# A decoder step on one core: the sample rows' compressed branch for all pairs at once, value pages a pair ahead, two w_ada steps later

## The chip, the cores and the metric
One core of a Trainium2 chip. The metric is the device time of one execution in microseconds, as the median of several runs. Engines: TensorE (PE; PEld is its weight load), VectorE (DVE), ScalarE (ACT), GpSimd (POOL), SyncE (SP). POOL issues the cache and window transfers, SP the weights and the outputs; both use the same 16 DMA engines.

## The reference
One layer of a decoder for 512 prompt rows and 64 sample rows (8 sequences of 8 new queries, each with 2048 cached positions), width 1024, 8 query heads, 2 key heads of 64:

- `mod = silu(c) @ w_ada + b_ada` gives six shifts, scales and gates; `h = rmsnorm(x) * (1 + scale) + shift`
- one projection `h @ w_in` gives queries, three pairs of keys and values, gates, and the three parts of a gated convolution (`u = cg * hc`, `y = bg * conv3(u)`)
- attention with three branches, gated and added. Compressed: keys and values of 32 positions each are made by a small two-layer net, softmax over them gives `o_cmp`, and the probabilities, summed over overlapping blocks and heads, give the importance of each 64-row block. Selected: the 16 best blocks (`top_k`), softmax over their rows. Window: the last 512 rows.
- `x += g1 * (concat(norm(o), norm(y)) @ w_o)`, then `x += g2 * swiglu(...)`.

For the sample rows the selected branch reads whole cache pages (`cache_k_slc`, `cache_v_slc`), and a mask made from the ranking leaves out the blocks that were not chosen.

## The kernel before
Everything is float32. Large products are split in a high and a low half and done as three products (lines 2444 to 2446). Order of the stages on PE: compressed keys and values of the cache, w_ada group 0, the projection (to 264.6 us), the sample attention (264.6 to 354.7), the prompt attention in steps `s` (to 442.8), w_o, the feed-forward part.

**Order.** Each engine has one instruction list, written by hand, and waits on semaphores. PSUM's eight banks are handed out by `plan_banks` (line 144): keys such as `("S", gp, i)` are laid in a ring over the banks, and `want_free` lets a key start only when the key before it in the same bank has been emptied. So the order of the keys couples PE with the engines that empty them. Keys here: `cv` (convolution part of the projection, group n, column block m, half h), `qT`, `qR`, `kTn` (turned queries and new keys), `kct` (turned compressed keys, four sequences each), `cS`, `cPT`, `imp`, `cO` (compressed scores, turned probabilities, importance, values), `pre`/`cmp` (the small net), `S`, `Sn`, `W`, `PT`, `O` (scores of pages, of new keys, of windows; turned probabilities; values), `ulast` (turned last rows), `yss` (sums of the convolution's squares).

**Weights.** `plan_weights` (line 242) lists the chunks in the order of use; SP loads chunk i into slot i % 4 of `wring` when chunk i - 4 has been read (`load`, line 686). `("ada", g, kk)` is slice kk of 8 of group g of w_ada; `ada_step(g, kk)` on PE (line 2466) reads it. Group 2 (the gates) is read in the sample stage, two steps per pair; group 1 in the prompt's steps listed in `ADA1_AT`. SP's list in the sample stage: two group-2 loads (four before it), wait for the pair's finished rows `o_row`, store them; after the fourth pair it reads the rows back, loads x, and then goes on with group 1 (lines 815 to 849).

**Pages.** The sample rows are done in four pairs of sequences, gp = 0 to 3. `cring` has four slots; key page (gp, b) lies in slot 2 + b and value page (gp, b) in slot b, so each has one buffer. POOL's list (lines 908 to 935) is: keys of pair 0, values of 0, keys of 1, then keys of gp + 1 and values of gp. A key page waits until DVE has turned the page before it (`turn_page`, line 1820), a value page until the values of the pair before are done (`want_filled(("O", gp - 1, 0))`), a window (two transfers of 256 KB) likewise for its own buffer.

**A pair.** PE: scores of the pages (line 2703, 64 instructions), window scores, turned probabilities (`turn_probs`), page values (`page_values`, line 2751, four quarters), values of new rows and of the window. DVE: masks and minima of the scores (line 1912), turned pages and windows of the next pair, heads. ACT: three exponentials, copies of the turned probabilities. Between them, for the next pair: compressed scores on PE, mask on DVE (`cmp_scores`), exponential on ACT, division on DVE (`cmp_probs`), turn on PE, copy on ACT, sums over the four heads of a group on DVE (`cmp_groups`), importance and values on PE (`cmp_values`), then ranking and selection on DVE (`cmp_rank`, `cmp_select`, lines 1805 to 1819: ten instructions, the last writes the mask of the pair into `selb`). For pair 0 this lies beside the last column blocks of the projection. `scores` of pair gp + 1 wait for both of its key pages turned; its masks wait for the last turned probabilities of gp, as they share one buffer.

The loop on PE, lines 2854 to 2896, before the change: `page_values(gp-1, 0..1)`, `cmp_scores(gp+1)`, `ada_step(2, 2gp)`, `window_scores(gp)`, `page_values(gp-1, 2)`, `turn_probs(0..2)`, rest of the values of gp - 1, `turn_probs(2..4)`, window values, `cmp_turn(gp+1)`, `turn_probs(4..6)`, `ada_step(2, 2gp+1)`, `cmp_values(gp+1)`, `scores(gp+1)`. In the last pair the first two prompt steps (s = 0 and 1) and the turned prompt keys and queries are mixed in; s = 2 starts at 354.7.

## Time and profile before
| | us |
|---|---|
| runs, median (lowest to highest) | 904.07 (903.22 to 908.59) |
| the profiled execution | 904.87 |
| its span in the trace | 903.1 |
| busy: PE, DVE, ACT, POOL | 845.4, 623.3, 374.8, 306.5 |
| projection ends, sample stage ends, prompt attention ends | 264.6, 354.7, 442.8 |

Times in the trace count from the start of the span. Busy time of an engine is the time in which it had an instruction; idle time before an instruction is put down to what released it. PEclk is the TensorE clock that was granted, as a share of 2.4 GHz.

### The profile page before, as it was taken

The page shows a single profiled execution, that of the slowest core. Times are in us where ns is not written, and L with a number is a line of the kernel's source. Part 1 is how long each engine was busy: PE and PEld are TensorE (multiplying, and loading weights), DVE is VectorE, ACT ScalarE, POOL GpSimd, SP SyncE. Part 2 cuts the span into 40 slices and gives each one's busy share as a digit, 9 for nine tenths or more (in the row PEclk, how much of TensorE's full clock was granted, in tenths as well). Part 3 has the DMA queues.
Part 4 walks back from the last instruction along what each step waited for, and adds up shares of the span by engine and source line. Part 5 has one row for each costly group of instructions (what it writes and reads, how often), then busy time and mean ns, then how long its engine had stood idle before and what let it go on. Part 6 is the DMA issues. An engine that isn't in the chain of part 4 may idle for free.

```text
span 903.1 us, 17110 instructions
## 1 busy us (share of the span) xinstructions
PE 845.4 (94%) x6685; PEld 722.8 (80%) x6685; DVE 623.3 (69%) x1220; ACT 374.8 (42%) x754; POOL 306.5 (34%) x303
## 2 busy tenths in 40 slices
PE   3879999999986888999999998999999999999998
PEld 2657788999964457667677898999999999888886
DVE  3347873698766665676576899888888888434434
ACT  1332352221236327658824754444444445322321
POOL 6756200000021222536201247777777773000000
PEclk9989999999998899999999999999999999999999
DMA  8999622264479685763002733333333325322201
GB/s 208 327 380 391 243 67 95 71 210 166 152 251 371 237 319 223 233 196 82 27 20 98 209 96 94 94 94 94 95 94 94 95 94 200 115 94 94 76 0 53
DMA packets 89166, 138.88 MB, mean 154 GB/s; under 512 B 9267, under 2 KB 59987, under 8 KB 84798
## 3 DMA queue, kind: packets, MB, share of 16 engines
q1 hardware_dynamic: 74866, 96.26, 33.0%
q0 software_dynamic: 9376, 40.31, 12.3%
q10 hardware_dynamic: 4844, 1.21, 0.7%
q8 instruction: 54, 0.88, 0.4%
q14 instruction: 26, 0.21, 0.1%
HBM read 130.58 MB, written 11.31 MB: 157 GB/s over the span
## 4 chain that ended last, share of the span: by engine, by line
PE 75%; DVE 7%; DMA 5%; POOL 5%; issue 4%; ACT 3%; DVEq 0%; ACTq 0%; POOLq 0%
PE bank L2444 19%; PE bank L2446 18%; PE bank L2445 18%; POOL arena L891 4%; PE bank L2438 3%; DMA arena<-in_cache_v_slc,idx 3%; PE bank L2512 2%; DMA arena<-in_cache_k_cmp,idq 2%; PE bank L2955 2%; PE bank L2454 2%; PE bank L2453 2%; PE bank L2473 2%; PE bank L2808 2%; PE bank L2987 2%; PE bank L2761 1%
## 5 line engine op out<-in xcount | busy, mean ns | idle before, releaser
L2444 PE MATMUL bank<-s,ring_hi 128*128 128x288 f32 x620 | 184.6, 298 | 3.2 <-DVE ring_lo L535 3.2
L2445 PE MATMUL bank<-s,ring_lo 128*128 128x288 f32 x620 | 183.6, 296 | 0.0
L2446 PE MATMUL bank<-s,ring_hi 128*128 128x288 f32 x620 | 183.0, 295 | 0.0
L2444 PEld LDWEIGHTS bank<-s,ring_hi 128*128 128x128 f32 x620 | 116.8, 188 | 3.9 <-DVE ring_lo L535 3.9
L2446 PEld LDWEIGHTS bank<-s,ring_hi 128*128 128x128 f32 x620 | 117.5, 189 | 0.0
L2445 PEld LDWEIGHTS bank<-s,ring_lo 128*128 128x128 f32 x620 | 117.0, 189 | 0.0
L535 DVE TENSOR_TENSOR ring_lo<-mem,ring_hi 128x512 fp32r<-128x512 f32 x84 | 108.2, 1324 | 0.9 <-POOL mem L987 0.5
L535 DVE TENSOR_TENSOR dn_w<-wring,dn_w 128x2048 fp32r<-128x2048 f32 (+1 forms) x11 | 23.1, 2096 | 65.9 <-ACT dn_w L532 65.9
L900 POOL DMA_INDIRECT arena<-in_cache_k_slc,idx x8 | 8.3, 1040 | 162.0 <-PE bank L2446 150.2
L2444 PE MATMUL bank<-dn_w,dn_hi 128*128 128x512 f32 x160 | 62.2, 389 | 0.0
L2445 PE MATMUL bank<-dn_w,dn_lo 128*128 128x512 f32 x160 | 62.2, 389 | 0.0
L2446 PE MATMUL bank<-dn_w,dn_hi 128*128 128x512 f32 x160 | 62.2, 389 | 0.0
L2444 PE MATMUL bank<-hhi,ws 128*128 128x288 f32 x192 | 56.8, 296 | 0.0
L2446 PE MATMUL bank<-h1hi,ws 128*128 128x288 f32 x192 | 56.6, 295 | 0.0
L2445 PE MATMUL bank<-h1hi,ws 128*128 128x288 f32 x192 | 56.5, 294 | 0.0
L532 ACT CAST dn_w<-wring 128x2048 fp32r<-128x2048 f32 (+1 forms) x11 | 19.3, 1757 | 83.0 <-PE bank L2446 83.0
L532 ACT CAST ring_hi<-mem 128x512 fp32r<-128x512 f32 x84 | 49.9, 618 | 6.5 <-POOL mem L979 2.3
L535 DVE TENSOR_TENSOR ring_lo<-wring,ring_hi 128x512 fp32r<-128x512 f32 x71 | 51.7, 734 | 0.5 <-ACT ring_hi L532 0.5
L979 POOL TENSOR_TENSOR mem<-wring 128x512 f32<-128x512 f32 x20 | 26.6, 1332 | 55.9 <-PE bank L2446 32.1
L532 ACT CAST ws<-wring 128x1024 fp32r<-128x1024 f32 (+2 forms) x18 | 21.8, 1247 | 48.4 <-PE bank L2454 27.2
L532 ACT CAST ring_hi<-wring 128x512 fp32r<-128x512 f32 x71 | 39.8, 616 | 0.0
L535 DVE TENSOR_TENSOR ws<-wring,ws 128x1024 fp32r<-128x1024 f32 (+2 forms) x18 | 25.9, 1468 | 18.2 <-ACT ws L532 18.0
(448 smaller groups left out, 2108.7 us busy)
## 6 DMA issues: line engine op xcount, KB each, us to landing
wring<-in_w_gu SPq DMA_DIRECT2D x44, 512.0 KB, 5.1
wring<-in_w_ada SPq DMA_DIRECT2D x16, 1024.0 KB, 12.8
wring<-in_w_in SPq DMA_DIRECT2D x10, 1024.0 KB, 6.4
wring<-in_w_down SPq DMA_DIRECT2D x10, 1024.0 KB, 5.0
wring<-in_w_ada SPq DMA_DIRECT2D x16, 512.0 KB, 6.6
proj<-in_x_prompt SPq DMA_DIRECT2D x4, 512.0 KB, 6.0
mem<-in_state_k_win POOLq DMA_DIRECT2D x8, 256.0 KB
mem<-in_state_v_win POOLq DMA_DIRECT2D x8, 256.0 KB, 8.6
```

The lines of the kernel that those rows point to most:

```text
L532: return copy(dst, src)
L535: return eng.tensor_tensor(dst, src, hi.bitcast(F32), ALU.subtract)
L891: pool.indirect_dma_start(cring[:, slot_of(i), 512 * n:512 * n + 512], None, a[name].rearrange("l n (c i s) k d -> (l n c i) (s k d)", i=4 ...
L979: ins = pool.tensor_tensor(dst, block_of(f, 0), block_of(f, 1), ALU.subtract)
L2438: return pe.transpose(dst, src, ident[0:P, 0:P])
L2444: pe.matmul(dst, sh, ml, start=first and k == 0, stop=False)
L2445: pe.matmul(dst, sl, mh, start=False, stop=False)
L2446: ins = pe.matmul(dst, sh, mh, start=False, stop=last and k == len(pairs) - 1)
L2453: pe.matmul(dst, s, ml, start=first and k == 0, stop=False)
L2454: ins = pe.matmul(dst, s, mh, start=False, stop=last and k == len(pairs) - 1)
L2473: ins = pe.matmul(ps(key)[32 * j:32 * j + 32, :], cT[:, 32 * kk:32 * kk + 32], w[:, j, :], start=kk == 0, stop=kk == 7)
L2512: ins = pe.matmul(dst, w1v[:, u % 2, j].rearrange("p r h -> p (r h)"), x[:, j // 2, j % 2], start=j == 0, stop=j == 7)
```

## The change
All four pairs' compressed branch is done once, under the last column blocks of the projection (group 2 of `cv`): eight compressed score products in the middle of (2, 1, 1), four turns behind (2, 2, 0), importance and values of all pairs after m = 2. DVE's parts stand between its own copies of the projection, the ranking of pairs 0 and 1 ahead of (2, 3, 0) and of pairs 2 and 3 ahead of (2, 3, 1); both turned groups of compressed keys are made after m = 0. The buffers move accordingly (`csb` and `cpg` into `selb`, which the selection overwrites later; `imp4` and two key buffers into free columns).

Value pages of pairs 0 and 2 go to `wring` as two chunks `("vp", gp, b)` between the w_ada chunks, those of pairs 1 and 3 to `cring`. POOL's list is written out anew. Of w_ada group 2 one step per pair stays, four lie in the last pair, and steps 6 and 7 go behind the last window values and to prompt step 2; group 1 starts at step 4. `turn_page` of the next pair is moved ahead of the window masks; `cmp_evac(17)` (copy of the last compressed values of the prompt, key `("cmp", 17)`) from ahead of the page transpose to behind it; the gates' rows are made at step 3 and stored at step 5.

```diff
-ADA1_AT = {2: 0, 3: 1, 5: 2, 6: 3, 8: 4, 9: 5, 11: 6, 13: 7}
+ADA1_AT = {4: 0, 5: 1, 6: 2, 7: 3, 8: 4, 9: 5, 11: 6, 13: 7}
+SAMPLE_LOADS = [[(2, 2)], [(2, 3)], [(2, 4), (2, 5)], [(2, 6), (2, 7), (1, 0), (1, 1)]]
+ADA2_LAST, ADA2_ROWS, GATES_OUT = 2, 3, 5
...
 def plan_weights():
-    c += [(("ada", g, kk), None) for g in (2, 1) for kk in range(8)]
+    for kk in range(8):
+        c.append((("ada", 2, kk), None))
+        if kk in (1, 3):
+            c += [(("vp", kk - 1, b), None) for b in range(2)]
+    c += [(("ada", 1, kk), None) for kk in range(8)]
...
# SP
-                for i in range(done + 6 + 2 * gp, done + 8 + 2 * gp):
-                    load(i)
+                for g, kk in SAMPLE_LOADS[gp]:
+                    load(chunk_of["ada", g, kk])
                 sp.wait_ge(o_row, gp + 1)
...
# POOL
             want_emptied(pool, ("chunks",))
-            pool.wait_ge(turned, 14)
+            pool.wait_ge(turned, 17)
+            value_page(0, 0)
             want_filled(pool, ("cv", 2, 1, 1))
-            key_pages(0)
-            value_pages(0)
-            key_pages(1)
-            for gp in range(1, 4):
-                if gp < 3:
-                    key_pages(gp + 1)
-                value_pages(gp)
+            key_page(0, 0)
+            key_page(0, 1)
+            pool.wait_ge(turned, 18)
+            value_page(0, 1)
+            want_filled(pool, ("cv", 2, 3, 1))
+            window(0, 0)
+            key_page(1, 0)
+            window(0, 1)
+            key_page(1, 1)
+            for b in range(2):
+                value_page(1, b)
+            window(1, 0)
+            key_page(2, 0)
+            key_page(2, 1)
+            window(2, 0)
+            key_page(3, 0)
+            want_filled(pool, ("O", 0, 0))
+            for b in range(2):
+                value_page(2, b)
+            window(1, 1)
+            key_page(3, 1)
+            window(3, 0)
+            want_filled(pool, ("O", 1, 0))
+            for b in range(2):
+                value_page(3, b)
+            window(2, 1)
+            window(3, 1)
...
# DVE, between its copies of cv (2, m, h)
+                    if (m, h) == (1, 1):
+                        cmp_scores()
+                    if (m, h) == (2, 0):
+                        cmp_probs()
+                    if (m, h) == (2, 1):
+                        cmp_groups()
+                    if (m, h) == (3, 0):
+                        cmp_importance()
+                        for gp in range(2):
+                            cmp_rank(gp)
+                            cmp_select(gp)
+                    if (m, h) == (3, 1):
+                        for gp in range(2, 4):
+                            cmp_rank(gp)
+                            cmp_select(gp)
+                        dve.wait_ge(y_square, 3)
+                        sum_squares(1)
...
-            cmp_evac(17)
             turn_page(0, 1)
...
-            cmp_importance(0)
-            cmp_rank(0)
-            cmp_select(0)
             dve.wait_ge(y_square, 4)
-            sum_squares(1)
...
             dve.wait_ge(y_summed, 3)
+            cmp_evac(17)
             turn_window(0)
...
                 if more:
-                    cmp_scores(gp + 1)
+                    turn_page(gp + 1, 0)
                 for i in range(4):
                     window_scores(gp, i)
...
                 if more:
-                    turn_page(gp + 1, 0)
-                    cmp_probs(gp + 1)
                     turn_page(gp + 1, 1)
-                    cmp_groups(gp + 1)
+                    turn_window(gp + 1)
...
# PE
+            ada_step(2, 0)
+            turn_last_rows()
             for i in range(4):
                 want_emptied(pe, ("qR", i))
             scores(0)
-            turn_blocks(1)
-            turn_last_rows()
+            for gp in range(3):
                 if gp:
                     page_values(gp - 1, 0)
                     page_values(gp - 1, 1)
                 window_scores(gp)
                 if gp:
                     page_values(gp - 1, 2)
+                    page_values(gp - 1, 3)
+                    new_values(gp - 1, 0)
+                turn_probs(gp, 0, 2)
+                if gp:
+                    window_values(gp - 1)
+                turn_probs(gp, 2, 4)
+                if gp == 0:
+                    sum_conv()
+                turn_probs(gp, 4, 6)
+                ada_step(2, gp + 1)
+                scores(gp + 1)
+                if gp == 2:
+                    turn_blocks(2)
+            page_values(2, 0)
+            page_values(2, 1)
+            ada_step(2, 4)
+            window_scores(3)
+            page_values(2, 2)
+            page_values(2, 3)
+            new_values(2, 0)
+            window_values(2)
+            turn_prompt_keys()
+            turn_probs(3, 0, 4)
+            turn_prompt_queries(0)
+            ada_step(2, 5)
+            turn_probs(3, 4, 6)
+            prompt_cmp_products(0)
+            page_values(3, 0)
+            page_values(3, 1)
+            prompt_scores(0)
+            page_values(3, 2)
+            page_values(3, 3)
+            new_values(3, 0)
+            turn_prompt_queries(1)
+            prompt_scores(1)
+            window_values(3)
+            ada_step(2, 6)
...
+                if s == ADA2_LAST:
+                    ada_step(2, 7)
```

## Rows read from the trace of the kernel before
**Rows 1.** The page's part 2, busy tenths in 40 slices of the span
```profile
PE   3879999999986888999999998999999999999998
```

**Rows 2.** By stretch: length, busy time (instructions) by engine, PEclk, DMA share, GB/s
```profile
270.80:288.00 17.20, 14.03 (x197) 7.71 (x197) 12.62 (x45) 12.02 (x27) 3.27 (x5) 0.80 0.98 382
288.00:309.40 21.40, 15.58 (x365) 8.91 (x361) 14.61 (x56) 7.15 (x16) 7.43 (x10) 0.84 0.55 205
309.40:327.40 18.00, 14.70 (x362) 8.47 (x362) 13.37 (x47) 7.44 (x18) 3.15 (x4) 0.91 1.00 397
327.40:354.70 27.30, 21.46 (x544) 17.06 (x544) 13.78 (x66) 11.39 (x33) 3.69 (x5) 0.87 0.73 288
264.60:354.70 90.10, 69.64 (x1536) 43.35 (x1532) 60.22 (x225) 40.51 (x100) 22.84 (x29) 0.85 0.80 311
```

**Rows 3.** TensorE's waits, 264.6 to 354.7: total us, times, longest us
```profile
PE bank L2761 <- DMA arena<-in_cache_v_slc,idx: 5.7, 3, 2.7
...
PE bank L2761 <- issue: 3.7, 1, 3.7
PE bank L2713 <- DVE mem L1528: 1.8, 1, 1.8
```

**Rows 4.** Lines and shapes, 264.6 to 354.7: busy us, mean ns, idle
```profile
L2624 PE MATMUL bank<-mem,uvT 128*64 128x127 f32 x12 | 2.1, 447 | 0.0
...
L2639 PE MATMUL bank<-cst,uvT 127*128 127x32 f32 x6 | 1.2, 282 | 1.2 <-DVE uvT L1797 1.2
...
L2438 PE MATMUL bank<-cst,uvT 128*127 128x128 f32 x3 | 1.1, 367 | 1.7 <-DVE uvT L1792 1.7
```

**Rows 5.** VectorE in order of time, 263 to 274: start, us, instruction
```profile
266.30 0.19 DVE L1809 MAX8 eight<-imps 128x8 f32<-128x30 f32 x1
...
267.68 0.31 DVE L1817 COPY selb<-sel 128x128 f32<-128x128 f32 x1
```

**Rows 6.** Cache pages issued by POOL (L900), 290 to 352
```profile
DMA to landing us min/median/max: 8.9/11.1/14.9
```

**Rows 7.** VectorE in order of time, 236.6 to 242
```profile
239.43 1.92 DVE L1778 COPY uvT<-bank 64x64 f32<-64x64 f32 x8
```

**Rows 8.** Instructions by line and shape, 264.6 to 354.7, VectorE
```profile
L1912 DVE CUSTOM_DVE_ANT_1 arena<-bank,selb 128x512 f32<-128x512 f32 x16 | 10.1, 685 | 0.1
...
L1829 DVE STREAM_TRANSPOSE hbuf<-arena 128x2048 f32<-128x2048 f32 x4 | 9.2, 2301 | 0.7 <-DMA arena<-in_cache_k_slc,idx 0.7
...
L1838 DVE STREAM_TRANSPOSE arena<-mem 128x1024 f32<-128x1024 f32 x4 | 5.0, 1245 | 0.1
```

**Rows 9.** Instructions by line, ScalarE, 282 to 287
```profile
L1086 ACT ACT_TABLE_LOAD x1 | 1.3, 1283 | 0.0
...
L1253 ACT ACTIVATE mem<-bank,epst 128x288 f32<-128x288 f32 x2 | 0.9, 486 | 0.0
```

**Rows 10.** W_ada loads of SP (L718), 264 to 354.7
```profile
DMA to landing us min/median/max: 6.5/8.2/10.3
```

**Rows 11.** TensorE in order of time, 378.9 to 381.1
```profile
380.04 1.07 PE L2473 MATMUL bank<-wring,cT 128*32 128x512 f32 x8
```

**Rows 12.** SP in order of time, 362 to 392
```profile
370.08 11.42 SPq L718 DMA_DIRECT2D wring<-in_w_ada  x4
```

**Rows 13.** W_ada loads of SP (L718), 369 to 383
```profile
DMA to landing us min/median/max: 11.9/12.8/13.7
```

**Rows 14.** By stretch, columns as in rows 2
```profile
267.60:277.80 10.20, 8.85 (x122) 3.68 (x118) 6.78 (x25) 4.16 (x11) 3.89 (x5) 0.50 1.00 415
...
291.40:298.30 6.90, 5.50 (x121) 2.69 (x121) 1.27 (x11) 2.42 (x6) 0.00 (x0) 0.51 0.20 77
...
349.30:352.80 3.50, 3.50 (x115) 3.17 (x105) 0.50 (x1) 0.40 (x3) 0.00 (x0) 0.53 0.51 198
```

**Rows 15.** By stretch, line 2713 alone: PE, PEld, PEclk, DMA, GB/s
```profile
266.40:269.62 3.22, 3.20 (x64) 0.89 (x64) 0.68 0.87 321
304.58:306.95 2.37, 2.35 (x64) 0.83 (x64) 1.00 1.00 373
```

More of the change, by code:

```diff
@@ L455, in decoder_kernel @@
         win_loaded = [sem(f"win_loaded{i}") for i in range(2)]
+        values_loaded = [sem(f"values_loaded{i}") for i in range(2)]
         gates_out, gates_in, gates_back = sem("gates_out"), sem("gates_in"), sem("gates_back")
@@ L800, in _ @@
                 bias(piece)
-            for i in range(done + 2, done + 6):
-                load(i)
+            for kk in range(2):
+                load(chunk_of["ada", 2, kk])
             sp.wait_ge(nrm_done, 11)
@@ L832, in x1_store @@
                 sp.dma_start(x1_rows[128 * t:128 * t + TM[t], :], xin[t][0:TM[t], :]).then_inc(x1_first_out if t < 2 else x1_out, 16)
-            for i in range(done + 14, g0 + 1):
+            for i in range(chunk_of["ada", 1, 2], g0 + 1):
                 load(i)
@@ L1228, in _ @@
                 more = gp < 3
-                if not more:
-                    prompt_keys_high()
-                    queries_high(0)
                 act.wait_ge(s_min, 2 * gp + 1)
@@ L1235, in _ @@
                                    accum_out=small[:, col:col + 1]).then_inc(s_exp, 1)
-                if more:
-                    cmp_exp(gp + 1)
+                if not more:
+                    prompt_keys_high()
                 act.wait_ge(s_min, 2 * gp + 2)
@@ L1240, in _ @@
                 for i in range(6):
-                    if i == 4 and more:
-                        cmp_turned(gp + 1)
+                    if i == 4 and not more:
+                        queries_high(0)
                     want_filled(act, ("PT", gp, i))
@@ L2035, in _ @@
                 link(dve.reciprocal(small[:, 116:118], small[:, 114:116]))
+                if not more:
+                    queries_low(0)
+                    cmp_masked(0)
+                    cmp_shifted()
             def inverse_sums(s):
@@ new lines, in cmp_values @@
+            def cmp_values():
+                key = ("imp",)
+                want_free(pe, key)
+                pe.wait_ge(c_group, 1)
+                for gp in range(4):
+                    ins = pe.matmul(ps(key)[:, 32 * gp:32 * gp + 32], cpx[:, 128 * gp:128 * gp + 128], cst[0:NC, C_OVL:C_OVL + 32],
+                                    start=True, stop=True)
+                fills(ins, key)
+                key = ("cO",)
+                want_free(pe, key)
+                want_emptied(pe, ("cPT",))
+                for gp in range(4):
+                    for j in range(4):
+                        c = 128 * gp + 32 * j
+                        ins = pe.matmul(ps(key)[32 * j:32 * j + 32, 64 * gp:64 * gp + 64], ctb[:, c:c + 32],
+                                        vcm[0:NC, 2 * gp + j // 2, 64 * (j % 2):64 * (j % 2) + 64], start=True, stop=True)
@@ L2657, in _ @@
                         want_free(pe, key)
-                        fills(products(ps(key)[:, 0:HALF], [((wv[0][:, k, f:f + 128], wv[1][:, k, f:f + 128]),
-                                                             (h1hi[k][:, cols], h1lo[k][:, cols])) for k in range(8)],
-                                       True, True), key)
+                        pairs = [((wv[0][:, k, f:f + 128], wv[1][:, k, f:f + 128]), (h1hi[k][:, cols], h1lo[k][:, cols]))
+                                 for k in range(8)]
+                        products(ps(key)[:, 0:HALF], pairs[0:4], True, False)
+                        if (n, m, h) == (2, 1, 1):
+                            cmp_scores()
+                        fills(products(ps(key)[:, 0:HALF], pairs[4:8], False, True), key)
+                        if (n, m, h) == (2, 2, 0):
+                            cmp_turn()
                     if n == 2:
@@ L2756, in page_values @@
                     want_free(pe, key)
-                vv = [cache(pe, 18 + 4 * gp + b) for b in range(2)]
+                vv = [value_rows(pe, gp, b) for b in range(2)]
                 for s in range(4 * q, 4 * q + 4):
@@ L2848, in _ @@
             scores(0)
-            turn_blocks(1)
-            turn_last_rows()
-            for gp in range(4):
-                more = gp < 3
+            for gp in range(3):
                 if gp:
@@ L2855, in _ @@
                     page_values(gp - 1, 1)
-                if more:
-                    if gp == 1:
-                        want_emptied(pe, ("kct", 1))
-                    cmp_scores(gp + 1)
-                ada_step(2, 2 * gp)
                 window_scores(gp)
```

283 lines of the change are left out of this document (120 added, 163 removed).

## The prediction

> **What bounds the kernel now.** I read the page's slices first: TensorE is the bound nearly everywhere, and the slices of 248 to 361 us are the long dent behind the start of the kernel [rows 1]. The table by stage shows that dent as the sample attention, 264.6 to 354.7: PE is busy 69.6 of 90.1 us and DVE 60.2, so PE stands 20.5 us idle, and nobody is full [rows 2]. The list of waits says for whom: value pages 5.7 us in three waits, and 3.7 put down to "issue" at the same product line [rows 3]; I take this one for a value page too, since the other operand had been copied long before. POOL issues the value pages of a pair only when the values of the pair before are done. The other waits, about 11 us, are the compressed branch and DVE: per pair its four small steps pass from PE to DVE and ACT and back, between the pair's own softmax steps. So the stage is bound by a chain that goes round once a pair. I measure it from first masked score to first masked score on DVE (T0 to T3): 270.8, 288.0, 309.4, 327.4, and the first full prompt step at 354.7, that is 17.2, 21.4, 18.0 and 27.3 us [rows 2].
>
> **What the change takes out of the chain.** The three pairs' compressed products (scores, importance, values and turns, four groups, the first 2.1 and the last 1.1 us) are 5.6 us of PE time in the stage [rows 4], and each pair's ranking and selection 1.7 us on DVE, MAX8 at 266.30 to the end of the copy at 267.99 [rows 5]. All value waits (9.4 us) go: the pages of a pair are issued when the values two pairs back are done, a whole period (over 12 us) ahead, against landings of 8.9 to 14.9 us [rows 6].
>
> **What it costs at the front.** The PE work is not gone; it lies under the projection, which PE bounds too, so there it is paid in full. DVE's serial work starts from the product group (2,2,1), in before filled at 253.2. Ahead of it now stand: four more key turns (0.6), three more pairs of scores (1.1), four turns of probabilities (1.05), and a new wait: with one more bank key the group (2,1,0) takes the bank of the first query turn, which DVE empties only in its copies from 239.43 on [rows 7], 1.3 us after PE is there. Together 4.1 us. Then DVE ranks all four pairs in a row, ahead of the first key page and the first masks: three more rounds, 4.9 us. `cmp_evac(17)` was moved behind all of it, and the first turn of last rows uses that bank, so the first scores can't run beside DVE as before (they were done at 269.6, a microsecond before DVE came): 2.0 more. Probabilities and groups left this place: 1.3 back. T0 = 270.8 + 4.1 + 4.9 + 2.0 - 1.3 = 280.5, 9.7 late. Bounds: 7 (a round hidden in the 1.3 us for which DVE waited there, and scores at full clock) and 12 (scores and turns at the lower clock).
>
> **The periods.** First pair: four masks at 0.61 pitch, two for the new keys and the minimum, 3.0; the page transpose that now stands ahead of the window masks, 2.3 [rows 8]; window masks and minimum 1.0; exponential 0.8; six copies to SBUF 3.0; then ACT's table load 1.3, root 0.3 and the two convolution sums 0.9, whose banks the next scores need [rows 9]; scores to their first full block 1.6. Sum 14.2, so T1 = 294.7 (before: 288.0). Second: DVE alone sets it: 3.0 + two page transposes 4.6 + window masks 1.0 + window transpose 1.2 + heads 0.95 + the prompt's key norm 1.5 + sums 0.35 = 12.6, T2 = 307.3. PE's work of a pair fits under it: the stage's 69.6 less 5.6, less about 11 for turns and scores of the prompt, the convolution and the first keys, less two w_ada steps 2.1, less some 8 that the lower clock added, over four: about 10.8. Third: the same without the norm, 11.1, plus a wait. Key page 3,1 has one buffer, freed at about 303.4; it queues on POOL behind two value pages and a window, 305.1, and lands 10 us later (between 8.9 and 14.9 [rows 6]), 1.6 later than DVE comes. T3 = 320.0 (before: 327.4).
>
> The Trainium skill (DMA: Bandwidth & Descriptors, "Anatomy of one DMA — SWDGE (gpsimd) path") gives a transfer from that queue as about 2.0 us plus its bytes over 436 GB/s, 4.4 us for a page by estimate; the landings above are two and three times that, with other transfers under way. By the rule there would be no wait for the key page, and the sum would come out 1.6 us smaller.
>
> **The queues.** The first pair's value pages go out on POOL from 239 on, around the key pages; SP loads two w_ada steps fewer there, so the same bytes land before 258, and DMA then rests until the windows: nothing. SP takes the w_ada loads one by one between its waits for a pair's rows: (2,2) goes when (2,0) is read and (2,3) behind the first rows at 305.3, read at about 304 and 316: in time by 5 us or more. Each is two transfers of 0.5 MB on a queue of its own, so nothing of POOL stands behind them.
>
> **The tail.** `ada_step(2, 4)` stands ahead of the last window scores. SP issues its weights only after the second pair's rows (heads done at 319.4 plus the store, so 320.0), and in this stage such a load took 6.5 to 10.3 us [rows 10]; I take 7.0, near the low end, since the value pages ahead of it are landing out by then: 327.0. PE has 1.2 us of value products to fill that. Then comes what PE did in the old tail, 21.5 us busy [rows 2], plus one w_ada step, 1.1 [rows 11], less those value products and about 1.3 that the lower clock had added there: 20.1 in a row. End 347.1 against 354.7: 7.6 us gained. Without that wait the end would be 342.5.
>
> **In the prompt.** Of the two w_ada steps moved back one stands at the end of the stage and one at step 2; steps 4 to 13 carry the other group as before, so PE's sum is unchanged. But the load that in before was issued at 370.08 [rows 12], 15.4 after the end of the stage, behind 2.4 MB of x, was one that step 8 read. Now the one read at step 6 stands at that place on SP. That step's product ran at 380.04, 25.3 after the stage's end [rows 11]; a load issued there landed 11.9 to 13.7 us later [rows 13], at 27.3 or more. PE waits 2.0 (to 3.8). The following loads are 2.6 us apart and the steps 4, so it is paid once. The gates' rows, now made at step 3 and stored at step 5, are read at step 17: nothing. SP's later loads all wait for PE, which is full there, so the rest of the kernel moves as it is.
>
> Sum: 7.6 - 2.0 = 5.6 less. The profiled execution took 904.87 (span 903.1 and 1.8 around it): 899.3. The median of the runs is 0.8 below it, so I say **898.5**.
>
> **Rivals.**
> *Everything on time (more gain).* K 3,1 and w_ada land as soon as they are wanted: T3 = 318.4, then 22.5 of PE work (20.1, the values 1.2 and the rest of the last scores), 340.9, and no wait at step 6: 13.8 gained, 890.3. For it: DMA carries 311 GB/s over the stage where the stretch of 309.4 to 327.4 shows 397 [rows 2], so there is room. Against: loads are held back by order on the queues, not by bytes.
> *Nothing gained.* The new chain is bound by transfers: a pair needs two key and two value pages, windows and a w_ada slice, about 6.3 MB, 15.9 us at 397 GB/s. T0 = 280.5 and three periods of 15.6 give 327.4 again: 904, within 3. For it: 288.0 to 309.4 ran with 0.55 of DMA, 309.4 to 327.4 with all of it [rows 2]. Against: from 276 on the stage needs only 11 pages, 6 window pairs and 5 w_ada steps, 20 MB, 50 us of 71.
> *Slower, by the clock.* In before PE stood still for 1.8 us ahead of the first scores [rows 3] and again behind them, and from 267.6 to 277.8 it was granted 0.50, the lower of its two levels, 1.2 GHz [rows 14]; the same scores took 3.20 there and 2.35 at full [rows 15]. The new front has PE idle 3.7 us before the last key turn and 2.4 after, and 4 to 5 before the w_ada step of the tail. If the lower level holds from 270 until the third pair (25 us more than in before), PE's 10.8 a pair become 19, six over the period, 12 in all, and with another such stretch in the tail 4 more: 899 + 12 to 16, 911 to 915. It decides from some 12 us of added lower level. Against: the four later falls in before, the last at 349.3, lasted 3.4 to 6.9 us [rows 14].
> The Trainium skill (TensorE: Matmul & The Clock Gate, "What's actually happening") says that the throttled rate is the default and that activity releases it; the trace agrees so far, as every fall stands behind an idle stretch.
>
> **How the numbers follow.** Forecast 0.42, and its own range is gains of 1 to 10 us: T0 and the key page 2 us each way, the w_ada landing +0.5 to -3.3, step 6 up to -1.8. On time 0.26, nothing gained 0.14, clock 0.18. A measurement here tells about 1% (9 us) from no change. Faster by over 1% (below 895.0): the on-time case and 0.09 of the forecast's, 0.35. Slower by over 1% (above 913.1): half of the clock's case, 0.09. Same: 0.56. The range runs from 888, just past the on-time case, to 909, where half the clock case is left out.
>
> **What would show it.** First masked score near 280.5, the four ranking rounds in one block before it, and PE idle there 6 us; no wait for `in_cache_v_slc`; periods of 14, 12.6 and 12.7; a PE wait for `wring` of 4 to 5 us before the last window scores and of 2 at step 6; first full prompt step near 347. The forecast is wrong if the periods stay above 15, if T0 is past 283, or if PEclk stays at 0.5 beyond 290.

## The result and the profile after

The changed kernel takes 921.63 us (median of five runs, 912.07 to 923.59) against 904.41 (median of five, 903.22 to 909.40): ratio 1.0158, 95% interval 1.0103 to 1.0213. It is slower, by 1.0 to 2.1%, where 898.5 was forecast, and outside the range of 888 to 909. The profiled execution is the shortest of the five: 912.07, span 910.3. A second profile of the same kernel (run `ctl`, below) took 918.08, span 916.3, and stands nearer the median, so both are read here.

By stretch, in us. The start is measured to the first product of L2445 (L2483 in the changed kernel), the stage's end to `prompt_scores(2)`, the prompt's end to the first product of w_o.

| | before | forecast | after | `ctl` |
|---|---|---|---|---|
| start to the projection | 113.2 | as before | 112.8 | 115.8 |
| from there to T0 | 157.6 | 167.3 | 167.7 | 167.5 |
| T0 to T1 | 17.2 | 14.2 | 15.7 | 15.6 |
| T1 to T2 | 21.4 | 12.6 | 12.2 | 12.6 |
| T2 to T3 | 18.0 | 12.7 | 19.2 | 19.3 |
| T3 to the end of the stage | 27.3 | 27.1 | 30.4 | 33.9 |
| prompt to w_o | 96.4 | 98.4 | 100.2 | 99.5 |
| from w_o on | 452.0 | 452.0 | 452.0 | 452.0 |

Two further profiles of the kernel before gave the same 157.6 for the second row, 17.9 and 18.0, 19.0 and 19.6, 17.1 and 17.9, 29.0 and 28.1, 94.9 and 96.7 for the rows behind it. The dent of [rows 1] has only changed its shape. The page of the changed kernel, PE's slices and the granted clock:

```profile
PE   3889999999976779899999998999999999999998
...
PEclk9989999999997988999999999999999999999999
```

The table by stretch, columns as in [rows 2], with the tail cut where the wait for w_ada ends:

```profile
280.50:296.20 15.70, 10.12 (x177) 6.42 (x166) 9.89 (x27) 9.91 (x18) 3.13 (x4) 0.89 0.95 375
296.20:308.40 12.20, 10.95 (x343) 7.23 (x338) 11.71 (x39) 5.96 (x12) 5.73 (x8) 1.00 0.49 176
308.40:327.60 19.20, 13.95 (x346) 9.31 (x338) 10.47 (x31) 6.28 (x12) 3.66 (x6) 0.82 0.95 360
327.60:333.70 6.10, 1.76 (x75) 1.30 (x70) 2.97 (x13) 2.83 (x6) 0.00 (x0) 0.98 1.02 404
333.70:358.10 24.40, 23.03 (x488) 17.25 (x488) 11.15 (x61) 8.73 (x28) 1.07 (x2) 0.80 0.57 211
264.60:358.10 93.50, 68.45 (x1526) 45.22 (x1524) 57.55 (x212) 36.17 (x82) 21.36 (x28) 0.85 0.73 275
```

Against [rows 2] PE and DVE have less to do in the stage (68.45 for 69.64, 57.55 for 60.22), as the change promises, but the stage is 93.5 us long and not 90.1. DMA is busy 0.95 in the third period, and full in the first part of the tail.

TensorE's waits in the stage, as in [rows 3]:

```profile
PE bank L2809 <- issue: 5.3, 2, 2.7
PE bank L2511 <- DMA wring<-in_w_ada: 3.8, 1, 3.8
PE bank L2476 <- DVE mem L1919: 3.6, 1, 3.6
PE bank L2761 <- DVE small L1958: 3.4, 2, 2.1
PE bank L2761 <- ACT mem L1283: 2.3, 1, 2.3
PE bank L2511 <- DVE mem L1556: 2.2, 1, 2.2
```

No wait for a value page is left. The largest line is now "issue" at L2809, the value products: PE stands still and no semaphore explains it. In order of time:

```profile
308.90 1.09 PE L2809 MATMUL bank<-arena,hbuf 128*32 128x64 f32 x60
312.66 0.31 PE L2809 MATMUL bank<-arena,hbuf 128*32 128x64 f32 x4 [2.67 <-issue]
...
314.32 1.91 PE L2809 MATMUL bank<-arena,hbuf 128*32 128x64 f32 x58
318.82 0.31 PE L2809 MATMUL bank<-arena,hbuf 128*32 128x64 f32 x6 [2.58 <-issue]
```

The 64 products of a pair's first two quarters break off after 60, the next 64 after 58, each time in the middle of a product loop that waits for nothing. The two halts (5.25 us) and PE's busy time (13.95) fill the 19.2 us of the third period, so PE alone sets it. Between the two halts lie 4 + 64 + 58 = 126 products, each with its weight load. The transfers tell what happens there. By queue (packets, MB, share of 16 engines), for the halt of 310.0 to 312.7:

```profile
q0 software_dynamic: 139, 0.96, 87.9%
q1 hardware_dynamic: 106, 0.08, 8.7%
q8 instruction: 1, 0.02, 2.2%
```

The queue named "instruction" moves one block of 16 KB (0.02 MB) inside the halt, and none in the 3.9 us before it: at 310.25 to 311.18, and at 316.47 to 317.50 in the second halt; PE goes on 1.5 and 1.3 us later. The block of the second halt started 3.8 us after PE went on at 312.66; the one after it starts at 320.26, 1.4 us after PE went on at 318.82, and costs no halt. The two stretches, columns as in [rows 2]:

```profile
312.66:316.47 3.81, 3.58 (x126) 2.75 (x126) 2.10 (x10) 1.98 (x4) 0.00 (x0) 0.55 1.05 423
318.82:320.26 1.44, 1.44 (x21) 1.26 (x22) 0.00 (x0) 0.22 (x1) 0.57 (x1) 0.84 0.93 367
```

DMA is busy in both, but in the long one POOL's transfers and SP's run together (0.59 and 0.43 of the engines), in the short one POOL's nearly alone (0.81 and 0.12). That is no rule: in `order` a block started 7.5 us after PE went on at 321.76, with 0.96 and 0.04. Which transfers hold a block up stays open.

The same sign stands in every profile of this case: between 262 and 366 us the seventeen of them hold 62 "issue" halts of 0.5 us or more, and each ends 1.2 to 1.7 us after a block of the instruction queue has ended. Not of this kind are the 0.7 us ahead of the prompt's compressed scores: they are alike in sixteen profiles, with the last block 1.7 to 5.0 us back. Below, "block halts" leaves these 0.7 out.

The Trainium skill (Runtime: NRT & Kernel Launch, "Instruction fetch mechanics") says that instructions come in blocks of 16 KiB, 256 instructions, by a DMA queue of the engine's own, and that the cost is mostly hidden. The trace agrees on the block (126 products and their loads are 252). It does not agree on "hidden": 2.7 and 2.6 us here.

### The profile page after: what moved, and what is told of

Read it like the earlier page. It is cut to its first block, busy times and chain, and to the rows that moved or that the text cites. A ratio compares the mean times of both kernels' runs of the same rounds, so it can differ in the third digit from the quotient of the medians.

```text
span 910.3 us, 17079 instructions
## 1 busy us (share of the span) xinstructions
PE 844.8 (93%) x6685; PEld 723.3 (79%) x6685; DVE 621.4 (68%) x1205; ACT 372.5 (41%) x747; POOL 307.1 (34%) x303
## 4 chain that ended last, share of the span: by engine, by line
PE 71%; DVE 9%; POOL 6%; issue 5%; DMA 4%; ACT 3%; SPq 1%; DVEq 0%; POOLq 0%; ACTq 0%
PE bank L2482 17%; PE bank L2484 17%; PE bank L2483 17%; PE bank L2476 4%; POOL arena L905 3%; PE bank L2550 3%; DMA wring<-in_w_ada 2%; DMA arena<-in_cache_v_cmp,idq 2%; PE bank L2511 2%; PE bank L2856 2%; PE bank L2491 2%; PE bank L2492 2%; PE bank L3000 2%; PE bank L3034 2%; PE bank L2761 1%
## 5 line engine op out<-in xcount | busy, mean ns | idle before, releaser
L2483 PE MATMUL bank<-s,ring_lo 128*128 128x288 f32 x620 | 182.9, 295 | 0.0
L2483 PEld LDWEIGHTS bank<-s,ring_lo 128*128 128x128 f32 x620 | 116.4, 188 | 0.0
L2483 PE MATMUL bank<-dn_w,dn_lo 128*128 128x512 f32 x160 | 62.2, 389 | 0.0
L2483 PE MATMUL bank<-h1hi,ws 128*128 128x288 f32 x192 | 56.5, 294 | 0.0
L544 ACT CAST dn_w<-wring 128x2048 fp32r<-128x2048 f32 (+1 forms) x11 | 19.3, 1757 | 83.0 <-PE bank L2484 83.0
L914 POOL DMA_INDIRECT wring<-in_cache_v_slc,idx x4 | 4.0, 1008 | 145.7 <-DVE uvT L1633 144.8
L1007 POOL TENSOR_TENSOR mem<-wring 128x512 f32<-128x512 f32 x20 | 27.1, 1355 | 53.9 <-PE bank L2484 30.1
L2550 PE MATMUL bank<-uvT,mem 128*128 128x256 f32 (+1 forms) x160 | 39.3, 405 | 2.7 <-DVE uvT L1633 2.7
L544 ACT CAST ws<-wring 128x1024 fp32r<-128x1024 f32 (+2 forms) x18 | 21.8, 1246 | 48.4 <-PE bank L2492 27.3
## 6 DMA issues: line engine op xcount, KB each, us to landing
wring<-in_w_ada SPq DMA_DIRECT2D x16, 1024.0 KB, 14.2
```

The lines of the kernel that those rows point to most:

```text
L544: return copy(dst, src)
L1007: ins = pool.tensor_tensor(dst, block_of(f, 0), block_of(f, 1), ALU.subtract)
L2483: pe.matmul(dst, sl, mh, start=False, stop=False)
L2550: ins = pe.matmul(dst, w1v[:, u % 2, j].rearrange("p r h -> p (r h)"), x[:, j // 2, j % 2], start=j == 0, stop=j == 7)
```

## The experiments

**The changed kernel again (`ctl`).** No edit.

> The changed kernel again, nothing edited. Its profiled execution took 912.07 us, and the median of five was 921.63. Theory A (TensorE's clock): the executions near 921 hold some 20 us more of the lower level than the profiled one, and a profile of such an execution shows them behind idle stretches of TensorE between 266 and 390, the rest of the table by stage standing as it was. Theory B: the 9 us are late transfers; then such a profile shows longer waits for w_ada or for pages and the same time at the lower level. Median 921, within 2; if the profile is one of 912, neither is told.

Measured: 919.07 (918.08 to 920.38), ratio 1.0148 (1.0113 to 1.0183); first masked score 167.5 behind the projection. The profile took 918.08 and differs from the other in two places, the start (3.0 us longer) and the tail (3.4). In the tail one more halt of 2.6 us stands at L2817, and the clock is lower:

```profile
330.90:364.70 33.80, 25.89 (x556) 18.41 (x555) 14.36 (x75) 14.12 (x46) 2.17 (x5) 0.78 0.59 227
```

PE is busy 25.9 us for the work of 24.8 in the other profile. So A holds in part, with a lower level and a halt in the tail; but between 265 and 400 the lower level lasts 34.1 us for 30.7, 3.4 more and not some 20, and half of the difference lies at the start, which neither theory had.

**The copy of the last compressed values (`cmp17`).** `cmp_evac(17)` back ahead of `turn_page(0, 1)`:

```diff
+            cmp_evac(17)
             turn_page(0, 1)
...
             dve.wait_ge(y_summed, 3)
-            cmp_evac(17)
```

> cmp_evac(17) back ahead of turn_page(0, 1). By the prediction's own term the turned last rows and the first scores then start 2 us earlier and stand finished when DVE comes: first masked score 278.5 instead of 280.5, stage end 2 us earlier. Theory A adds: with a shorter idle stretch ahead of the first scores less lower level follows, up to 10 us. If the copy is not what holds TensorE there (the two further rounds of ranking do), the first masked score stays within 0.5 us.

Measured: first masked score 168.1 behind the projection (167.5 in `ctl`), 917.16 (915.74 to 919.17), ratio 1.0118 (1.0071 to 1.0164). The median is 1.9 us below `ctl` though no wait went; the two medians of the changed kernel itself, 921.63 and 919.07, are 2.6 apart, so differences of this size say little. The term of 2.0 us is wrong; DVE still waited for the scores, 3.7 us here. What holds PE stands in the changed kernel's DVE list: the copy of the new keys (L1556, 128x128) comes behind the page turn, and `ada_step(2, 0)` needs its bank.

```profile
272.50 2.31 DVE L1862 STREAM_TRANSPOSE hbuf<-arena 128x2048 f32<-128x2048 f32 x1
274.73 0.25 DVE L1556 COPY mem<-bank 128x128 f32<-128x128 f32 x1
...
275.89 1.22 DVE L1871 STREAM_TRANSPOSE arena<-mem 128x1024 f32<-128x1024 f32 x1
280.51 0.69 DVE L1958 CUSTOM_DVE_ANT_1 arena<-bank,selb 128x512 f32<-128x512 f32 x1 [3.40 <-PE bank L2761]
```

**The copies first (`kfirst`).**

```diff
+            evac(("kTn",), kTn, ...)
+            cmp_evac(17)
             turn_page(0, 1)
-            evac(("kTn",), kTn, ...)
```

> DVE copies the turned new keys and the last compressed values ahead of the turn of the second key page, not behind. In the changed kernel ada_step(2, 0) waited for the copy of the new keys, 2.2 us, since it takes that bank. First masked score 1.5 to 2 us earlier (166 behind the first projection product instead of 167.6), TensorE's wait of 2.2 us ahead of ada_step(2, 0) under 0.5. If the last rows' bank, not that copy, held the scores, nothing moves.

Measured: 165.6, so 2 us earlier, and the wait ahead of `ada_step(2, 0)` fell from 2.2 to 0.5:

```profile
PE bank L2476 <- DVE mem L1919: 3.6, 1, 3.6
...
PE bank L2511 <- DVE mem L1556: 0.5, 1, 0.5
```

The time is 917.52 (915.61 to 923.59), 1.5 us below `ctl` and inside the spread; ratio 1.0155 (1.0107 to 1.0203). In its profile the tail took 34.0 us and the prompt 102.0, where `ctl` had 33.9 and 99.5.

**Rankings later (`rank`).** The ranking of pairs 2 and 3 from ahead of (2, 3, 1) to behind the windows of the first pair:

```diff
-                        for gp in range(2, 4):
-                            cmp_rank(gp)
-                            cmp_select(gp)
...
                     turn_window(gp + 1)
+                    if gp == 0:
+                        for g in range(2, 4):
+                            cmp_rank(g)
+                            cmp_select(g)
```

> DVE ranks and selects for pairs 2 and 3 behind the windows of the first pair, where it waited for the second pair's scores, instead of ahead of the first masks. First masked score 3.2 us earlier (164.3 behind the first projection product), TensorE's wait of 3.6 us for the last product's copy under 1; the first period stays 15.7, as it is held by ACT's root and not by DVE. If the first period grows by the 3.2, DVE bounds it.

Measured: T0 at 164.8, 2.7 to 3 earlier, as expected, and the wait of 3.6 us is 0.3; but the first period is 16.4 and the second 13.1, so 1.3 to 1.6 of it was given back at once. 918.80 (913.35 to 920.88), ratio 1.0121 (1.0079 to 1.0164).

**Weights of (2, 4) earlier (`load24`, `loads`).** `load24` moves (2, 4) from the third list to the second; `loads` also (2, 3) to the first:

```diff
-SAMPLE_LOADS = [[(2, 2)], [(2, 3)], [(2, 4), (2, 5)], ...]
+SAMPLE_LOADS = [[(2, 2)], [(2, 3), (2, 4)], [(2, 5)], ...]
...
+SAMPLE_LOADS = [[(2, 2), (2, 3)], [(2, 4)], [(2, 5)], ...]
```

> SP issues the weights of ada_step(2, 4) behind those of (2, 3), at about 307 instead of 325. The 3.8 us wait for wring before the last window scores goes. Theory 1 (that wait set the end of the stage): stage end 3 to 4 us earlier, 354 to 355, total about 908 in the profile, or more if the lower level behind that wait goes too. Theory 2 (TensorE's 'issue' halts at the value products of the second pair are late instruction fetches, held up by page transfers): 1 MB more at 307 to 312 makes the halts of 2.7 and 2.6 us as long or longer, and half of the gain is lost.

> The whole kernel with three issues on SP moved: weights of (2, 3) to the first pair (292, DMA nearly empty), of (2, 4) to the second (307), (2, 5) alone in the third. The wait for wring before the last window scores (3.8 us) goes; by late fetch the halts of the second pair get no shorter, as (2, 4) takes the place of (2, 3) in their traffic. End of the stage 3 us earlier. By the clock theory half of that is given back in a lower level that falls elsewhere: 916 to 918 in the median; without it 915 to 916.

Measured: the wait for `wring` in the stage is gone in both, and the halts at L2809 stay, 2.4 and 3.4 us, then 2.7 and 3.4 (5.3 in sum before, 5.8 and 6.1 now). Tails 29.9 and 27.2 us. Times 918.62 (915.11 to 920.12), ratio 1.0135 (1.0086 to 1.0184), and 917.65 (916.43 to 918.94), ratio 1.0145 (1.0116 to 1.0174): 0.4 and 1.4 us below `ctl`, not the 908 of theory 1. PE's work in the tail of `loads` is that of `ctl`, at a higher clock:

```profile
335.20:362.40 27.20, 22.01 (x560) 16.11 (x555) 14.47 (x75) 13.00 (x41) 1.73 (x4) 0.94 0.59 221
```

22.0 us busy at 0.94 against 25.9 at 0.78. In these two profiles what the removed wait returns depends on where the lower level falls: in `loads` 10.2 us of it lay in the third period (6.8 in `ctl`), which grew to 21.3.

**Without the value pages of pair 2 (`noval`, `noval23`).** Leaves out the two value pages of pair 2; its products read those of pair 0. `noval23` also issues the weights of (2, 3) in the first list.

```diff
-            for b in range(2):
-                value_page(2, b)
...
-            eng.wait_ge(values_loaded[b], 8 * gp + 16)
+            eng.wait_ge(values_loaded[b], 16)
```

> Leaves out the two value pages of pair 2 (2 MB, issued at 303 to 305); its products read pair 0's pages, which stay in the ring. Theory 2 (late instruction fetch behind page transfers): fetches of 16 KB that started 3.8 to 4.2 us after TensorE entered a block start about 1.4 us after it, as in quiet stretches, and the two halts of 2.7 and 2.6 us at L2809 shrink to under 1 us each; the rows of the second pair are stored 4 us earlier. The key page (3, 1), which landed 14.1 us after its issue, lands about 5 us earlier, and the stage ends 4 to 6 us earlier. Rival (the halts come from the program's own order, a semaphore that the profile does not show): halts stay as they are.

> Leaves out the value pages of pair 2, as the run noval, and lets SP issue the weights of ada_step(2, 3) as soon as the slot is read (about 292 instead of 307), so that neither pages nor weights stand in DMA when the second pair's value products run. Late fetch behind transfers: both halts at the value products (0.6 and 4.9 us in noval, 2.7 and 2.6 in the changed kernel) come to under 1 us each. Rival (something else in the program): a halt of 2 us or more stays.

Measured: in `noval` the first halt shrank to 0.6 and the second grew to 4.9; its block, wanted from 318.4, started only at 320.9. The key page had landed at 318.9; a window and the weights of (2, 3) were under way, and landed at 323.0 and at 321.4 and 324.1:

```profile
PE bank L2807 <- issue: 5.5, 2, 4.9
```

With these weights out of the way too, in `noval23`, the halts are 0.5 and 1.6:

```profile
PE bank L2807 <- issue: 2.1, 2, 1.6
```

and the third period is 15.1 for 19.2. So at this place the halts follow the bytes under way, not the program's order, and the weights count beside the pages: with the pages alone gone the sum stayed at 5.5. Over the whole stage they did not go: `noval23` has 1.1 us of them in the second period and 2.1 in the tail, 5.3 in all for 5.9 in the changed kernel. "Both under 1 us" was missed twice. The times are 915.34 (913.59 to 917.54) for `noval`, ratio 1.0100 (1.0053 to 1.0148), which is 3.7 us below `ctl` though the third period took 19.1, and one run of 918.34 for `noval23`, whose tail took 33.6.

**Wide products between the narrow ones (`adae`).** `ada_step(2, 2)` and `(2, 3)` ahead of the page values, weights earlier:

```diff
                 if gp:
+                    ada_step(2, gp + 1)
                     page_values(gp - 1, 0)
...
-                ada_step(2, gp + 1)
+                if gp == 0:
+                    ada_step(2, 1)
```

> On TensorE the steps (2, 2) and (2, 3) go from the end of a pair to the start of the next, ahead of the page values; their weights and those of (2, 4) are issued at 280 to 298, that of (2, 5) at 310. Late fetch: eight wide products take 1.1 us on few instructions, so a block lasts longer, and no weights are under way at 312 to 320; the two halts (2.7 and 2.6) come to under 2 us in sum, the third period to 16 or less, and the wait of 3.8 for the weights of (2, 4) goes. If the halts do not come from fetch, they stay and only the 3.8 goes.

Measured: halts 2.2 and 4.1, third period 19.4, 920.20 (918.86 to 921.61), ratio 1.0145 (1.0112 to 1.0179). The wait for `wring` went, the halts did not: a miss. The wide products lie ahead of the first halt; the block between the two halts holds none of them, and its 126 narrow products took 2.3 us at a clock of 1.00 (3.6 at 0.55 in the changed kernel), against a block that started 4.0 us after PE went on. And the weights of (2, 5) were issued at 317.1, not 310, so weights were under way in the second halt after all.

**Key page or halts (`order`).**

```diff
             key_page(3, 0)
+            key_page(3, 1)
             want_filled(pool, ("O", 0, 0))
             for b in range(2):
                 value_page(2, b)
             window(1, 1)
-            key_page(3, 1)
```

and `window(1, 0)` ahead of `value_page(1, b)`.

> POOL issues the window of the second pair and the key page (3, 1) ahead of the value pages that stood before them; nothing else changes. In the changed kernel the key page (3, 1) was issued at 306.8 behind two value pages and a window and landed 14.1 us later, and DVE waited 5.5 us for it. Theory K (that page sets the third period): it lands by 316, DVE's wait goes and the third period falls from 19.2 to 15 or 16. Theory H (TensorE's two fetch halts set it, 5.3 us, as the bytes under way are the same): DVE's wait goes, but the third period stays within 1 us.

Measured: 919.57 (916.00 to 921.50), ratio 1.0141 (1.0095 to 1.0187). DVE no longer waits for that page; it waits for the window that came behind it, and then longer for PE:

```profile
326.92 1.25 DVE L1871 STREAM_TRANSPOSE arena<-mem 128x1024 f32<-128x1024 f32 x1 [6.25 <-DMA mem<-in_state_k_win]
...
333.53 0.69 DVE L1958 CUSTOM_DVE_ANT_1 arena<-bank,selb 128x512 f32<-128x512 f32 x1 [4.48 <-PE bank L2761]
```

The third period is 21.4: PE is busy 14.9 us, 13.7 us of the period lie at the lower level, its halts are 1.7 and 3.6 (5.3, as before), and it waits 1.2 for a window. Theory K falls: the wait for that page is gone and the period is longer. `noval` says the same, where the page landed 5.3 us after T2 and not 12.4, and the period stayed. Theory H had said "within 1 us"; the 2.2 more are the window's 1.2 and 1.0 of busy time at the lower clock.

**The w_ada load of step 6 (`w12`).**

```diff
-... (1, 0), (1, 1)]]
+... (1, 0), (1, 1), (1, 2), (1, 3)]]
...
-            for i in range(chunk_of["ada", 1, 2], g0 + 1):
+            for i in range(chunk_of["ada", 1, 4], g0 + 1):
```

> SP issues the weights of prompt steps 6 and 7 (group 1, slices 2 and 3) ahead of the wait for the fourth pair's rows and of the x loads, at 358 and 363 instead of 373. TensorE's wait of 3.2 us at step 6 goes. The prompt attention (from its step 2 to the first product of w_o) took 99.5 to 102.1 in the changed kernel and its variants, and 94.9 and 96.4 before; by the waits alone it comes to 96.5 to 99, by the clock theory the stretch at the lower level behind that wait (3.4 to 9.3 us) goes too and it comes to 95 to 96. Median 3 to 5 us below the changed kernel's.

Measured: 915.78 (913.90 to 917.03), ratio 1.0106 (1.0072 to 1.0140). The prompt takes 95.5 us and PE's clock there is 1.00 (0.99 in `ctl` at 99.5, 0.96 in `kfirst` at 102.0):

```profile
363.80:459.30 95.50, 92.82 (x931) 65.52 (x928) 62.56 (x190) 71.39 (x195) 45.25 (x69) 1.00 0.50 152
```

The wait of 3.2 us and the lower level behind it are gone, and the gain arrives in its stage; `best1` and `bestorder`, which contain the edit, show the same prompt (95.5 and 96.2). The median is 3.3 us below `ctl`, but the two intervals of the ratio overlap, so the total alone would not show it.

**All together (`best1`, `bestorder`).** `best1` is `kfirst`, `rank`, `adae` and `w12`; `bestorder` adds `order`, moves the rankings ahead of the turn of the window, and copies the convolution sums out before ACT's root:

```diff
+                        frees(act.copy(yrs[...], ps(("yss", h))[:, 0:HALF]), ("yss", h))
                     nrm(2)
-                        frees(act.activation(yrs[...], ps(("yss", h))[:, 0:HALF], ACT.Sqrt, ...), ("yss", h))
+                    act.activation(yrs[...], yrs[...], ACT.Sqrt, ...)
```

> The last three together with the copies of kfirst. By the terms: 2.0 + 3.2 at the front, 3 to 5 in the third period, 3.8 in the tail, 3.2 at step 6: 15 to 17 us less than the changed kernel's 919 to 921, that is 903 to 906, level with the kernel before; by the clock theory up to 5 more, as TensorE stands idle less.

> best1 with the ranking of pairs 2 and 3 ahead of the turn of the window (where DVE waited 5 us for its transfer), POOL's order of the run order, and ACT's two convolution sums copied out of their banks before the table load, so that the next scores need not wait for the root (2.3 us). First period 18.3 to 14 or 15, third 20.2 to 18 or less, the rest as best1: 5 to 7 us less than its 909.8, that is 903 to 905 against 905 of the kernel before.

Measured: 909.82 (906.89 to 914.28), ratio 1.0047 (1.0021 to 1.0074), and 909.65 (903.50 to 913.49), ratio 1.0032 (1.0001 to 1.0063). Both win back 9 to 10 us of the changed kernel's loss, neither beats the kernel before, and both miss the 903 to 906 that were expected. In `bestorder` T0 comes at 162.1 and the first period is 13.7, as expected; then a halt of 3.5 us appears in the second period, which had none in `best1`, and the third takes 19.8. TensorE's waits of its stage:

```profile
PE bank L2811 <- issue: 8.9, 3, 3.5
PE bank L2819 <- issue: 2.5, 1, 2.5
...
PE bank L2832 <- issue: 1.4, 1, 1.4
...
PE bank L2763 <- issue: 1.2, 1, 1.2
```

These block halts are 14.0 us in the stage, where the changed kernel had 5.9, `ctl` 8.7 and `best1` 7.3. Against `best1`, T0 and the first period gained 7.6 us and the block halts grew by 6.7: what was saved in waits came back as late instruction blocks.

**The kernel before, twice more (`bef`, `bef2`).** No edit.

> The kernel before again, nothing edited. Its first projection product ran at 113.2 us of the span, and in the profiled executions of the changed kernel and its variants at 112.8, 115.8, 116.7, 116.4 and 118.1, though no engine's list differs up to there. If this is spread that both kernels have, this profile may stand anywhere from 112 to 118, and all behind it as before (first masked score 157.6 behind the first product, end of the sample stage 84 behind the first masked score, within 1.5). If it stands at 113 again, the early part speaks for a cost of the change that the program's order does not show.

> The kernel before once more, for the early part. Its first projection product stood at 113.2 and 114.5; in twelve profiles of the changed kernel and its variants at 112.8 to 118.8, mean 116.3. Spread of both: this one may stand at 116 or more. A cost of the change: 113 to 115.

Measured: 903.82 and 904.96; projection at 114.5 and 113.2. All fourteen profiles of the changed kernel and its variants lie between 112.8 and 118.8, twelve of them above 115. So the 2 to 3 us of the early part look like a cost of the changed kernel, though no engine's work differs there and the same bytes are moved. Its cause stays open. `bef` also shows how differently the waits of [rows 3] fall in another execution of the same program:

```profile
PE bank L2761 <- issue: 5.7, 3, 2.8
...
PE bank L2769 <- issue: 3.0, 1, 3.0
PE bank L2761 <- DMA arena<-in_cache_v_slc,idx: 2.2, 1, 2.2
```

That is 8.7 us of block halts and 2.2 for a value page; `bef2` has 4.5 and 3.9. In the profile of [rows 3] it is 4.3 and 5.7: there the 3.7 us are a block halt, while the two long ones among the 5.7 are waits for pages, as the list says, since PE goes on 0.4 and 0.5 us after the nearest block, too soon for the 1.2 to 1.7 of the halts.

## Why the prediction was wrong

**Right.** T0: 167.7 behind the projection for a forecast of 167.3. The value pages wait no more. T1 to T2 is DVE alone: 12.2 for 12.6, DVE busy 11.7 of it. Behind w_o nothing moved. T0 to T1 has the chain that was forecast, 1.5 us longer: ACT's six copies took 3.7 (0.8 of it waiting for PE) for 3.0, and the next scores came 2.6 behind the convolution sums for 1.6.

**T0, right by chance in one term.** The product group (2, 2, 1) was copied 2.9 us later and not 4.1 (256.12 for 253.19); DVE's own work to the turn of the window adds 3.4 (rankings 4.9 less what left); and DVE then waits 3.4 for the scores, where the step "`cmp_evac(17)` ... 2.0 more" stood. `cmp17` shows that this copy had no part in it, `kfirst` that 2 us of it were the copy of the new keys.

**The step that failed: "I take this one for a value page too", and with it "All value waits (9.4 us) go" and a third period without a halt ("the same without the norm, 11.1, plus a wait").** The 3.7 us that the list of waits put down to "issue" was no page but a late instruction block: in [rows 3]'s halt, 289.1 to 292.8, the queue "instruction" moved its block at 290.36. Such halts don't go with the value pages. The three profiles of the kernel before have 4.3, 8.7 and 4.5 us of them in the stage, the two of the changed kernel 5.9 and 8.7: the change hardly adds to them, but the forecast had let 3.7 go and left none. They stand where narrow products run in a row while transfers fill DMA: the scores of pair 2 and the values of pair 1 now follow one another at 306 to 320, and value pages, windows, key page and w_ada are under way beside them.

Term of the sum: T2 to T3 took 19.2 for 12.7. The forecast gave it to DVE, with PE's 10.8 of work under it; it was PE, 13.95 us busy and 5.25 halted. The 10.8 was right at full clock (10.95 in the second period, PEclk 1.00); the third had 0.82, and 3.0 us more for as many products. The halts had no term at all. The named term, the key page, was off as well (landing 14.1 us and not 10), but `noval` and `order` show that it did not decide.

**The tail.** The chain was the one forecast (rows of pair 1, then the load of (2, 4), then the window scores), but SP stored the rows and issued the load 5.0 and 5.3 us later than the forecast 320.0. Of that 1.1 stood in T2 already; the rest is less than the two halts:

```profile
324.98 0.33 SPq L833 DMA_DIRECT2D o_rows<-uvT  x1
325.35 2.18 SPq L732 DMA_DIRECT2D wring<-in_w_ada  x4
```

Landing 8.3 us for 7.0; then 24.4 us to the end for "20.1 in a row": PE was busy 23.0 of them, at a clock of 0.80. "Less ... about 1.3 that the lower clock had added" took the lower level as something that goes with the old stalls. In `ctl` it is more still.

**Step 6.** A wait of 3.2 for 2.0, inside the range given (to 3.8), and a lower level behind it (PEclk 0.96 over the prompt in `kfirst`, 1.00 in `w12`) that had no term.

**The clock's rival** (911 to 915, chance 0.18) had the sign, less than the size (some 6 to 10 us slower than before, for 17 measured), and the wrong place. At the front the lower level lasted 6.8 us, less than the 10.2 of [rows 14]; it comes instead behind each halt of the third period, behind the wait for w_ada and behind step 6. In the profiled execution its sum from 265 to 400 is the 30.7 us of the kernel before; in `ctl` it is 34.1, in `kfirst` 41.0, and in the two further profiles of the kernel before 20.5 and 34.1, so this sum alone does not tell the kernels apart. The rival **nothing gained** (15.6 us a pair, bound by transfers) was nearest for the third pair in so far as DMA was 0.95 busy there, but the bytes held PE by way of the instruction fetch and not by late pages.

For the profile of 918 the differences to before are 2.6 (start) + 9.9 - 1.6 - 8.8 + 1.3 + 6.6 + 3.1 = 13.1 of the 13.2 us between the spans. The 9.9 paid at the front and the 10.4 won back in the first two periods are near the forecast (9.7 and 11.8). The third period, forecast 5.3 shorter, came 1.3 longer; tail and prompt added 9.7, forecast 1.8; the 2.6 at the start stay unexplained.

## What to carry to other kernels

An idle stretch put down to "issue" in the middle of a product loop is not to be given to the nearest transfer: look whether the instruction queue moved a block inside it or ended one just before PE goes on (here 1.2 to 1.7 us), and count such halts as a cost that stays and wanders with the traffic. Long rows of short products are where they fall, so packing such rows together while DMA is full can cost what the packing saves. And where TensorE's idle time is cut in one place, see where the next idle stretch lies before booking the gain: of the seven edits that removed a wait here, six changed the median by 1.1 us more to 1.5 less against `ctl`, no more than two sets of runs of one kernel differ (2.6), and only the one behind which nothing was late (`w12`) returned its wait: 4 us in its stage, 3.3 in the median.

## What was not expected of the hardware

- An instruction block of 16 KB, 126 products with their loads, started 1.5 us after PE went on in the block before where DMA was at rest (`noval`, 323.27), and 3.8 (changed kernel) to 7.5 us (`order`) after it where the engines were full, but once only 1.4 at 0.93 busy. It took about 1 us, and PE went on 1.2 to 1.7 after its end. Where the 126 narrow products took less than that sum, PE halted, for up to 4.9 us.
- The clock's part shows at the same work, the tail of `loads` and of `ctl`: 22.0 us busy at a granted clock of 0.94, 25.9 at 0.78.
- The first 115 us, with the same lists and bytes, take 113.2 to 114.5 us in three profiles of the one kernel, and 115.7 or more in twelve of fourteen of the other.
